# Hybrid NSA and MoBA transformer block on one core: whole-array matmuls against zero-padded keys and values, and another order of the output-weight products

### What is the reference?

```python
for i in range(2):
    a = nsa_mixer(x, ...) if i == 0 else moba_mixer(x, ...)
    x = layer_norm(ALPHA * x + a, ln1_g[i], ln1_b[i])
    f = (silu(x @ wg[i]) * (x @ wu[i])) @ wd[i]          # 1024 -> 2816 -> 1024
    x = layer_norm(ALPHA * x + f, ln2_g[i], ln2_b[i])
```

### What was edited?

It has four parts.

1. **Scores.** `kk` becomes `kz`, with a slot for each head: head 0's keys stand on partitions 0 to 63 of slot 0, head 1's on 64 to 127 of slot 1, and zeroes fill the rest. One product of the 128 partitions of `qT` with both slots gives both heads: 256 columns for the first half of the rows, 512 for the second, each in one bank, each followed by its mask.
2. **Values.** `values` becomes wider, with zeroes between the heads' columns, so that a slice of 128 columns holds one head's values and 64 columns of zeroes; both heads add into all 128 partitions. GpSimd writes the zeroes of `kz` and `values` (three large writes; the third again for MoBA's layout).
3. **Compression.** All of K and then all of V, both on PSUM partitions 0 to 59, with V in the columns behind K; one Gelu of 60 x 512; four transposes instead of two. `hid_rows` moves into `arena`.
4. **Output weights.** Another order of the eight groups, and ScalarE's and VectorE's work on the fourth unit moves ahead of the last outputs.

```diff
-            return t, s, (64 * s, 64 * s), branch == 0, branch == 1
+            return t, s, (128 * s + 64, 128 * s), branch == 0, branch == 1
...
-            return i, i, (128 * i, 128 * i + 64), True, True
+            return i, i, (192 * i, 192 * i + 64), True, True
...
+            nc.gpsimd.memset(kz[:, :, :, :], 0.0).then_inc(consts, 1)
...
             load_gain(0)
+            gp.wait_ge(hid_done, 1)
+            nc.gpsimd.memset(values, 0.0).then_inc(v_zero, 1)
             roots(0)
+            gp.wait_ge(pv_done, NSA_JOBS)
+            nc.gpsimd.memset(values, 0.0).then_inc(v_zero, 1)
             roots(1)
...
+                if k == Q0:
+                    act.wait_ge(consts, 2)
...
-            for kv in range(2):
-                at = slice(HD * kv, HD * kv + KV * NCMP)
-                last = nc.scalar.activation(hid_rows[at, :], ps[at, 6, 0:HID], ACT.Gelu_apprx_tanh)
-            last.then_inc(hid_rows_ready, 1)
+            nc.scalar.activation(hid_rows[0:KV * NCMP, :], ps[0:KV * NCMP, 6, :],
+                                 ACT.Gelu_apprx_tanh).then_inc(hid_rows_ready, 1)
...
+                round_to(u + 4)
                 for i in range(jobs - 2, jobs):
                     if job(i)[4]:
                         outputs_hi(i)
-                round_to(u + 4)
...
+                rest_to(u + 4)
                 for i in range(jobs - 2, jobs):
                     if job(i)[4]:
                         outputs_lo(i)
-                rest_to(u + 4)
...
-            for j in range(CS):
-                for kv in range(2):
-                    last = nc.tensor.matmul(ps[HD * kv:HD * kv + KV * NCMP, 6, 0:HID],
+            for kv in range(2):
+                for j in range(CS):
+                    last = nc.tensor.matmul(ps[0:KV * NCMP, 6, HID * kv:HID * (kv + 1)],
...
                 for half in range(HALF):
                     keys = P * (half + 1)
-                    for h in range(2):
-                        on = slice(HD * h, HD * (h + 1))
-                        nc.tensor.matmul(ps[:, s_bank(b, h), P * half:P * half + keys], qT[on, q, P * half:P * (half + 1)],
-                                         kk[on, k, 0:keys], start=half == 0, stop=False)
-                for h in range(2):
-                    diagonal = ps[:, s_bank(b, h), :].rearrange("p (c k) -> p c k", k=S)[:, :, 0:P]
-                    last = nc.tensor.matmul(diagonal, ident_b[:, :], causal[:, :, :], start=False, stop=True)
+                    dst = ps[:, 2 - 2 * half + b, 0:2 * keys]
+                    nc.tensor.matmul(dst, qT[:, q, P * half:P * (half + 1)], kz[:, k, :, 0:keys],
+                                     start=True, stop=False)
+                    last = nc.tensor.matmul(dst.rearrange("p (h k) -> p h k", h=2)[:, :, keys - P:keys],
+                                            ident_b[:, :], causal[:, :, :], start=False, stop=True)
...
                 for h in range(2):
-                    nc.tensor.matmul(dst[HD * h:HD * (h + 1)], values[:, 0, cols[h]:cols[h] + HD],
-                                     probsT[:, b, S * h:S * (h + 1)], start=j0 > 0, stop=False)
-                for h in range(2):
-                    last = nc.tensor.matmul(dst[HD * h:HD * (h + 1), P:S], values[:, 1, cols[h]:cols[h] + HD],
-                                            probsT[:, b, 512 + P * h:512 + P * (h + 1)], start=False, stop=last_one)
+                    c = slice(cols[h], cols[h] + P)
+                    nc.tensor.matmul(dst, values[:, 0, c], probsT[:, b, S * h:S * (h + 1)],
+                                     start=j0 > 0 and h == 0, stop=False)
+                    last = nc.tensor.matmul(dst[:, P:S], values[:, 1, c], probsT[:, b, 512 + P * h:512 + P * (h + 1)],
+                                            start=False, stop=last_one and h == 1)
...
-                        c = i - (jobs - 2)
-                        if c == 0:
+                        if i == jobs - 2:
+                            pe.wait_ge(lo_ready, u + 1)
                             pe.wait_ge(a_lo_ready, a0 + 4)
                             pe.wait_ge(p_ready, j0 + jobs - 1)
-                        pe.wait_ge(lo_ready, u + c + 1)
-                        rows_by_weights(u + c, 0, 1, 2 + c)
+                        half = i - (jobs - 2)
+                        last = rows_by_weights(u, 0, half, 2 * half)
+                        if half == 1:
+                            last.then_inc(w_used, 1)
...
-                for unit in range(2):
-                    rows_by_weights(u + unit, 0, 0, unit).then_inc(w_used, 1)
                 for half in range(HALF):
-                    for unit in range(2, 4):
+                    for unit, tiles, c in ((1, 0, 1), (2, 1, 0), (3, 1, 1)):
                         pe.wait_ge(lo_ready, u + unit + 1)
-                        pe.wait_ge(a_lo_ready, a0 + 8)
+                        if unit == 2:
+                            pe.wait_ge(a_lo_ready, a0 + 8)
                         if unit == 3 and half == 1:
                             turn_x(l, 0)
-                        last = rows_by_weights(u + unit, 1, half, 2 * half + unit - 2)
-                        last.then_inc(sums_done if half == 0 else w_used, 1)
+                        last = rows_by_weights(u + unit, tiles, half, 2 * half + c)
+                        if half == 1:
+                            last.then_inc(w_used, 1)
+                        elif unit > 1:
+                            last.then_inc(sums_done, 1)
```

More of the change, by code:

```diff
@@ L87, in build @@
         arena = sb("arena", [P, 8192])
-        values = arena[:, 0:2048].rearrange("p (h n) -> p h n", h=HALF)
+        values = arena[:, 0:3072].rearrange("p (h n) -> p h n", h=HALF)
         probs = arena[:, 3072:4608].rearrange("p (b n) -> p b n", b=2)
@@ L512, in exp @@
                             last = nc.scalar.activation(probs[:, b, at:at + keys],
-                                                        ps[:, s_bank(b, h), P * half:P * half + keys], ACT.Exp,
+                                                        ps[:, 2 - 2 * half + b, h * keys:(h + 1) * keys], ACT.Exp,
                                                         bias=neg_max[:, j0 + i, half, h:h + 1],
@@ L590, in nsa_values @@
                 act.wait_ge(w_used, U_WO0)
-                copy(values[:, :, 0:512], ps[:, 6:8, :]).then_inc(evac, 1)
+                act.wait_ge(v_zero, 1)
+                copy(values[:, :, 0:1024].rearrange("p h (n t d) -> p h n t d", t=2, d=HD)[:, :, :, 1, :],
+                     ps[:, 6:8, :].rearrange("p h (n d) -> p h n d", d=HD)).then_inc(evac, 1)
             def moba_values(n):
                 act.wait_ge(w_used, U_MOBA + 2 * (4 + n) + 2)
-                copy(values[:, :, 512 * n:512 * (n + 1)], ps[:, 6:8, :]).then_inc(evac, 1)
+                tiles = values[:, :, 768 * n:768 * (n + 1)].rearrange("p h (t c) -> p h t c", c=192)
+                sums_of = ps[:, 6:8, :].rearrange("p h (t j d) -> p h t j d", j=2, d=HD)
+                for j in range(2):
+                    last = copy(tiles[:, :, :, 128 * j:128 * j + HD], sums_of[:, :, :, j, :])
+                last.then_inc(evac, 1)
             attend(**NSA, evacuate_values=nsa_values)
@@ L791, in row_maxima @@
                             neg_max[:, j0 + i, half, :],
-                            ps[:, s_bank(b, 0):s_bank(b, 1) + 1, P * half:P * half + keys], AX.X, ALU.max, negate=True)
+                            ps[:, 2 - 2 * half + b, 0:2 * keys].rearrange("p (h k) -> p h k", h=2), AX.X, ALU.max, negate=True)
                     last.then_inc(max_ready, 1)
@@ L1074, in _ @@
             pe.wait_ge(hid_rows_ready, 1)
-            for m in range(2):
-                last = nc.tensor.transpose(ps[:, 6, HID + P * m:HID + P * (m + 1)],
-                                           hid_rows[:, P * m:P * (m + 1)], ident[:, :])
+            for a in range(4):
+                last = nc.tensor.transpose(ps[:, 6, 64 * a:64 * a + KV * NCMP],
+                                           hid_rows[0:KV * NCMP, P * a:P * (a + 1)], ident[0:KV * NCMP, 0:KV * NCMP])
             last.then_inc(hidT_done, 1)
@@ L1087, in _ @@
                 nc.tensor.matmul(ps[:, 1, 0:64], w2k_sb[:, m, :, :].rearrange("p t d -> p (t d)"),
[L1088 removed]
+                                 hidT[:, 0, m, :, :].rearrange("p g n -> p (g n)"), start=m == 0, stop=m == 1)
             for hb in range(2):
```

19 lines of the change are left out of this document (8 added, 11 removed).

### Where does the old version spend its time?

One profiled execution on the slowest core, in us unless ns is written; L12 is line 12 of the kernel. 1 busy time (PEld: TensorE's weight loads), 2 busy tenths in 40 slices (PEclk: granted clock), 3 DMA queues, 4 the chain that ended last, 5 costly groups with the idle time before them and its releaser, 6 DMA issues.

```text
span 693.5 us, 8675 instructions
## 1 busy us (share of the span) xinstructions
PE 653.0 (94%) x3274; PEld 520.2 (75%) x3274; DVE 405.6 (58%) x529; ACT 309.2 (45%) x434; POOL 21.9 (3%) x64
## 2 busy tenths in 40 slices
PE   5899989998899999999997999989799999999995
PEld 4697865567688888888875888757578888888883
DVE  3645488875855544444458565675865444454446
ACT  4624557754253333444433544683343333444430
POOL 2000000000100000000002000000200000000001
PEclk9999999999999999999999999999999999999998
DMA  8954150002665554555543745303356555555501
GB/s 299 415 218 182 62 183 1 2 10 112 194 232 181 181 181 181 184 188 193 195 154 134 266 169 180 157 1 122 121 190 235 181 181 185 185 190 195 198 14 60
DMA packets 18282, 112.97 MB, mean 163 GB/s; under 512 B 2768, under 2 KB 3024, under 8 KB 5584
## 3 DMA queue, kind: packets, MB, share of 16 engines
q1 hardware_dynamic: 16384, 103.18, 41.3%
q10 hardware_dynamic: 720, 5.24, 2.0%
q0 software_dynamic: 1152, 4.19, 1.7%
HBM read 111.56 MB, written 1.05 MB: 162 GB/s over the span
## 4 chain that ended last, share of the span: by engine, by line
PE 76%; DVE 13%; ACT 4%; issue 2%; POOL 2%; SPq 1%; DMA 1%; POOLq 0%; DVEq 0%
PE ps L963 23%; PE ps L965 22%; PE ps L964 22%; DVE w_lo L640 3%; ACT arena L512 2%; DVE neg_max L790 1%; PE ps L1220 1%; DVE bn L856 1%; DVE x L851 1%; PE ps L1137 1%; DVE x L874 1%; DMA raw<-stream 1%; DVE arena L807 1%; PE ps L1068 1%; POOL rstd L367 1%
## 5 line engine op out<-in xcount | busy, mean ns | idle before, releaser
L640 DVE TENSOR_TENSOR w_lo<-raw,w_hi 128x2048 fp32r<-128x2048 f32 (+1 forms) x98 | 220.1, 2248 | 137.9 <-ACT w_hi L385 137.7
L963 PE MATMUL ps<-w_hi,a_hi 128*128 128x512 f32 x592 | 238.5, 403 | 16.3 <-DVE w_lo L640 11.4
L964 PE MATMUL ps<-w_lo,a_hi 128*128 128x512 f32 x592 | 233.5, 394 | 0.0
L965 PE MATMUL ps<-w_hi,a_lo 128*128 128x512 f32 x592 | 233.3, 394 | 0.0
L385 ACT ACTIVATE w_hi<-raw 128x2048 fp32r<-128x2048 f32 (+1 forms) x98 | 184.0, 1877 | 110.1 <-PE ps L965 103.4
L963 PEld LDWEIGHTS ps<-w_hi,a_hi 128*128 128x128 f32 x592 | 113.0, 191 | 43.4 <-DVE w_lo L640 12.3
L965 PEld LDWEIGHTS ps<-w_hi,a_lo 128*128 128x128 f32 x592 | 112.8, 191 | 24.5
L964 PEld LDWEIGHTS ps<-w_lo,a_hi 128*128 128x128 f32 x592 | 112.8, 191 | 22.2
L963 PE MATMUL ps<-w_hi,h_hi 128*128 128x512 f32 x160 | 62.4, 390 | 0.0
L965 PE MATMUL ps<-w_hi,h_lo 128*128 128x512 f32 x160 | 62.3, 389 | 0.0
L964 PE MATMUL ps<-w_lo,h_hi 128*128 128x512 f32 x160 | 62.2, 389 | 0.0
(11 more groups left out here) (144 smaller groups left out, 499.8 us busy)
## 6 DMA issues: line engine op xcount, KB each, us to landing
raw<-stream SPq DMA_DIRECT2D x94, 1024.0 KB, 4.8
gain<-norms POOLq DMA_DIRECT2D x8, 512.0 KB, 5.0
arena<-w ACTq DMA_DIRECT2D x4, 1024.0 KB, 8.1
raw<-stream SPq DMA_DIRECT2D x4, 512.0 KB, 8.5
twice<-x_cols SPq DMA_DIRECT2D x4, 256.0 KB, 7.3
x<-x_rows ACTq DMA_DIRECT2D x1, 1024.0 KB, 4.9
out<-x SPq DMA_DIRECT2D x4, 256.0 KB, 2.1
wg_raw<-w_gates SPq DMA_DIRECT2D x1, 192.0 KB, 9.7
```

The lines of the kernel that those rows point to most:

```text
L640: return nc.vector.tensor_tensor(dst, a, b, ALU.subtract)
L963: nc.tensor.matmul(dst, hi, m_hi, start=start, stop=False)
L964: nc.tensor.matmul(dst, hi, m_lo, start=False, stop=False)
L965: return nc.tensor.matmul(dst, lo, m_hi, start=False, stop=stop)
```

### How fast was the old version?

| | us |
|---|---|
| median of 3 executions | 694.1 |
| lowest and highest | 691.79 and 695.23 |
| the profiled execution | 695.23 |
| its span in the trace | 693.5 |
| TensorE busy | 653.0 |
| VectorE busy | 405.6 |
| ScalarE busy | 309.2 |
| GpSimd busy | 21.9 |

### What did the forecast say?

TensorE, busy 94% of the span, was taken to bound the kernel. The terms 6.8 + 8.6 + 0.9 + 3.1 - 5.1 = +14.3 us gave 709.5 for the profiled execution, 708.4 us as a median, range 703 to 715.

### Did it help?

Change in run time: +1.6%.

| | before | changed |
|---|---|---|
| median, us | 694.43 | 705.91 |
| lowest and highest, us | 691.79 and 695.23 | 702.02 and 707.03 |
| span of the traced execution, us | 693.5 | 704.3 |

The changed kernel is slower: the ratio is 1.0156, with a 95% interval from 1.0121 to 1.0192, which is +11.5 us on the medians. The forecast was +14.3 us, to 708.4.

What follows compares the result with a forecast made beforehand.

Steps and rivals of the forecast that it cites:

- First layer, +6.8: Compression's first layer: 64 records run one after another instead of in 32 paired slots, 6.8 us more, none hidden.
- NSA attention, +8.6: NSA attention from job 2's scores: whole-array scores and values lengthen the stage from 55.6 to 64.2 us.
- the 0.4 us of cover: NSA job loop: TensorE's 7.0 us of work covers the 6.6 us VectorE and ScalarE chain, so the turning wait goes.
- the 1.7 us for a slow start: Start of the NSA attention: 1.7 us added for TensorE's lower clock after an idle 2.03 us.
- The idle time ahead of it, 2.03 shrinking to 1.2: TensorE's idle ahead of job 2's NSA scores absorbs 0.86 us growth of two earlier score sets, at no cost.
- MoBA, +0.9 and +3.1: Two MoBA score sets grow by 0.9 us; the MoBA attention grows by 3.1 us, including a filling wait of 0.6 to 0.8.
- Order, -5.1: Output-weight groups: new order hides half 0's norm, saving 2.7 us in the first layer and 2.4 us after MoBA.
- Zeroes, 0 with 3.5 as the bound: GpSimd's zero writes cost nothing; at most 3.5 us if the write at the start slows VectorE.
- Rival 1: Half-array pairs don't run side by side and mode changes are the true cost: 686 us; chance 0.05.
- Rival 2: Reordering pays nothing, or zeroes hold VectorE, or the loop's cover fails: +3.5 to +5, 712 to 714 us; chance 0.15.
- as worked out: Whole kernel: the summed terms hold, giving 707 to 710 us; chance 0.6.
- rival 3: Start of NSA: clock stays high as idle shrinks, 1.7 us less; with more filling hidden 705 to 706 us; chance 0.15.

Runs made afterwards that it cites:

- part 4 alone: The kernel before with only the new output-weight group order and the fourth unit's rounding moved ahead of the last outputs; 687.76 against 692.97 us, ratio 0.9921.
- the second trace: The kernel before, unaltered, run once more for a second profiled execution; its span is 688.5 us (693.5 in the first trace).
- the second trace of the changed kernel: The changed kernel, unaltered, run once more for a second profiled execution; its span is 703.6 us (704.3 in the first trace).

### Why was the forecast right, and where it missed?

**First layer, +6.8.** The rows gave +6.9 and the kernel with it alone +6.6. The reason given, neighbours that use the same half, is shown by the kernel that kept the halves and changed only the order.

**NSA attention, +8.6.** The work was sized well: scores 1.51 us where 1.55 was taken, values 1.31 for 1.30, a pair of jobs 7.39 for 7.43. The wait at the turning went and the 0.4 us of cover held. The step that failed is the 1.7 us for a slow start, taken from the earlier trace rows as if it belonged to that place. It stood in the sum on both sides, so it was meant to cancel, but of the fourteen traces of this study only two have it, the first of the kernel before and the one of part 4 alone, and none of the six with zero-padded scores. The stage grew by 6.9 us between the first two traces, 1.7 less than forecast, and by 8.1 between the second two, in which neither start is slow. The forecast without the 1.7 is 62.5 us, and 62.44 and 62.45 were seen. For before the same subtraction leaves 53.9 where 54.38 was seen: a slow stretch at the start cost 1.2 us there and not 1.7. Part of the difference is a wait of 0.20 us at the first turning, which only the second trace has.

**The idle time ahead of it, 2.03 shrinking to 1.2.** 1.23 us in the second trace of the changed kernel; in the first there was none, after its slow stretch.

**MoBA, +0.9 and +3.1.** +0.8 and +2.7. Both terms were slightly too large, by about half a microsecond together: scores and masks take 1.51 us and not 1.55, and the filling wait is 0.41 us in the changed kernel's trace, where 0.6 to 0.8 was taken.

**Order, -5.1.** -5.0 by the two stages of the changed kernel. The part alone gave -5.2, but that agreement is in part luck, as its stages show only 3.4 us. Half 0's norm is hidden as worked out in both layers. The small wait for the MoBA tiles, forecast at 0.3 us, is 0.20 in its row. What the forecast did not see is that the second half of this part, the move of the fourth unit's work, is a loss: in the kernel before it makes waits of 0.41 and 1.07 us, and in the changed kernel, whose attention leaves VectorE more time, 0.20, with 0.5 us of stage behind MoBA to be had by undoing it.

**Zeroes, 0 with 3.5 as the bound.** 0, by the kernel that only adds them.

**The sum.** The stages without a slow stretch give 8.1 + 6.9 + 0.8 + 2.7 - 5.0 = +13.5 us, where the forecast had 14.3: the difference is mostly the half microsecond of the start and that of MoBA. The parts timed on their own give 11.1 + 6.6 - 5.2 = +12.5 us. The medians gave +11.5, and between them and the stages the clock plays in. The sum was made against one execution of before at a mean granted clock of 0.984 and took over that clock for the changed kernel. Over all its executions in this study the changed kernel has a mean of 0.988 (37 of them, median 705.4 us) and the kernel before 0.983 (59, median 692.9), which is +12.5 us. At the same clock the difference is larger: medians of 707.0 and 693.9 us at 0.984 (+13.1), of 705.4 and 690.4 at 0.986 (+15.0; only three executions of before). That the changed kernel is slow less often is measured; why is open. A wait taken away could be a place less for a slow stretch, but no run tests it: the kernels with the new order alone have 0.986 and 0.987, those with the scores or the values alone 0.983 and 0.985, and the changed kernel with the old order 0.986, so the order alone does not explain it. That part of the miss is nothing the forecast had in it, and the closeness of 705.9 to 708.4 owes something to luck: the terms of the work were right to half a microsecond, those of the clock were not.

**The rivals.** Rival 1 (the pairs are not real, 686 us) is ruled out by the kernel with K and V one after the other. Rival 2 (the reordering pays nothing) is ruled out by the kernels with the order alone. The measured 705.9 us does not lie in the band called "as worked out" (707 to 710) but in that of rival 3, the clock stays high at the start of NSA (705 to 706). Its outcome came true in both traces of the changed kernel, and the second has the shorter idle time that it named, 1.23 us for 1.2. Its reason is not shown. The kernel with the values alone waits 2.02 us at that place, as the kernel before did, and its granted clock in the 4 us behind is 1.00 against 0.57.

### What carries over to other kernels?

Look whether the matmuls on half of the array stand in pairs in the queue: two neighbours on different halves take the time of one, and fewer, fuller instructions with zeroes in them cost the pairing. Where two edits fill the same wait, their prices are not those measured singly (a pair of jobs: +0.26 and +0.22 us became +0.89). Before a stretch of one trace goes into a sum as a cost of its place, look at a second execution of the same program.

### What did the runs show of the hardware that was not expected?

A stretch of the program can run at the lower clock in one execution and not in the next, with the same wait ahead of it. In the changed kernel's first trace two waits of TensorE are followed by matmuls at the lower level:

```profile
85.78 3.45 PE L1111 MATMUL ps<-kcz,qT 128*128 128x32 f32 x23 [0.60 <-DVE blocks_mem L766]
...
387.85 0.72 PE L971 MATMUL ps<-w_hi,a_hi 128*128 128x512 f32 x1 [0.75 <-DVE a_lo L648]
388.37 0.63 PE L972 MATMUL ps<-w_lo,a_hi 128*128 128x512 f32 x1
```

In its second trace the same two waits have high clock behind them (the first row of each trace shows only the part of the 32 products that a short window cuts out; the whole takes 5.37 us in the first trace and 3.73 in the second):

```profile
88.46 1.72 PE L1111 MATMUL ps<-kcz,qT 128*128 128x32 f32 x14 [0.60 <-DVE blocks_mem L766]
...
388.85 0.50 PE L971 MATMUL ps<-w_hi,a_hi 128*128 128x512 f32 x1 [0.87 <-DVE a_lo L648]
389.18 0.40 PE L972 MATMUL ps<-w_lo,a_hi 128*128 128x512 f32 x1
```

A matmul of 512 columns takes 0.63 us in the one and 0.40 in the other. So the wait does not decide it. At 388 us the granted clock is low from the first matmul behind the wait of 0.75 us on, and so it was behind the 2.03 us ahead of job 2's scores, but not behind the same 2.02 us in the kernel with the values alone. At 86 us it is otherwise: the granted clock is still 1.00 for 1.8 us behind the wait and falls to 0.50 at 87.6 us, in the middle of 32 products of 32 columns, to rise again at 94.4. Ten of the fourteen traces have a slow stretch there. What brings it no run shows. The Trainium skill, "TensorE: Matmul & The Clock Gate", section "HAM oscillation — how this bites in real kernels", ties a return to the lower level to waits for data. The places at 100 and 388 us agree with it, with the difference from one execution to the next beside it; the one at 86 us, where the clock fell while TensorE was busy, does so less well.

Most of the spread between executions goes with it: of the 59 executions of the kernel before, those at a mean clock of 0.981 have a median of 693.6 us (12 of them), those at 0.988 one of 688.9 (6). A difference of 0.4% between single executions of two kernels can therefore be the clock's, and a stage's own rows at the same level tell the two apart.
